# One attention phase, its softmax work dealt out anew among GpSimd, VectorE and ScalarE

### What does this kernel compute?

```python
def windowed_attention(q, k, v, k_ctx, v_ctx, sinks):
    # each query sees keys within +-128, all 256 context keys and a sink logit
    ...
    p = softmax_with_sink(jnp.concatenate([s_loc, s_ctx], axis=-1), sink)
    ...

def _diff_attention(dq, dk, dv, lam):
    s = jnp.einsum('bqhjd,bkhjd->bhjqk', dq, dk).astype(jnp.float32) * ATTN_SCALE
    p = jax.nn.softmax(s, axis=-1)
    a = (p[:, :, 0] - lam * p[:, :, 1]).astype(dv.dtype)
    return jnp.einsum('bhqk,bkhe->bqhe', a, dv)

def _gqa_attention(gq, gk, gv):
    s = jnp.einsum('bqhgd,bkhd->bhgqk', gq, gk).astype(jnp.float32) * ATTN_SCALE
    p = jax.nn.softmax(s, axis=-1).astype(gv.dtype)
    return jnp.einsum('bhgqk,bkhd->bqhgd', p, gv)
```

### What was edited?

GpSimd gets the multiplication of each single map by its inverse sum. VectorE keeps the peaks, the inverses and, for differential pairs, the mixing of the two maps; it now copies each turned map whole, 0 to `keys`. ScalarE keeps the exponentials and the copies of the outputs. The transposes wait for one semaphore of the copies where there were two, and for a separate one where the map is a mixed one.

```diff
@@ -709,17 +709,18 @@
     N = len(pairs)
     sides = [1 if pr["diff"] else 2 for pr in pairs]
     turns = np.cumsum(sides).tolist()
-    wide = np.cumsum([n * (pr["keys"] > 512) for n, pr in zip(sides, pairs)]).tolist()
     with core.phase(name) as ph:
         prob = ph.sb("prob", [P, 4, T + 8])
         prob_t = ph.sb("prob_t", [P, 4, T])
         shift = ph.sb("shift", [P, 4])
         sums = ph.sb("sums", [P, 4])
         inv = ph.sb("inverse", [P, 4])
-        s_done, peak_ready, p_ready, prob_ready, t_done, pt_act, pt_dve, o_done, o_out, vec_link = (
-            ph.sem("scores_done"), ph.sem("peak_ready"), ph.sem("exp_done"), ph.sem("probs_ready"),
-            ph.sem("turned"), ph.sem("pt_scalar"), ph.sem("pt_vector"), ph.sem("out_done"),
-            ph.sem("out_copied"), ph.sem("vec_link"))
+        s_done, peak_ready, p_ready, inv_ready, first_ready, prob_ready, t_done, pt_ready, o_done, o_out, \
+            vec_link = (
+            ph.sem("scores_done"), ph.sem("peak_ready"), ph.sem("exp_done"), ph.sem("inverse_ready"),
+            ph.sem("first_map_ready"), ph.sem("probs_ready"), ph.sem("turned"), ph.sem("turned_copied"),
+            ph.sem("out_done"), ph.sem("out_copied"), ph.sem("vec_link"))
+        mixed_ready = ph.sem("difference_ready")
         block = ph.block()
 
         def scores(i):
@@ -731,9 +732,7 @@
 
             return turns[p] - sides[p] + i + 1
 
-        def wides(p, i):
-
-            return wide[p] - (sides[p] - i - 1) * (pairs[p]["keys"] > 512)
+        firsts = np.cumsum([pr["diff"] for pr in pairs]).tolist()
 
         def columns(p):
             return pairs[p]["keys"] + masked
@@ -773,12 +772,12 @@
                                          skip_group_check=True).then_inc(s_done, 1)
 
             def transpose(p, i):
-                pe.wait_ge(prob_ready, turn(p, i))
+                if pairs[p]["diff"]:
+                    pe.wait_ge(mixed_ready, firsts[p])
+                else:
+                    pe.wait_ge(prob_ready, turn(p, i) - firsts[p])
                 if turn(p, i) > 1:
-                    pe.wait_ge(pt_act, turn(p, i) - 1)
-                    before = wides(p, i) - (pairs[p]["keys"] > 512)
-                    if before:
-                        pe.wait_ge(pt_dve, before)
+                    pe.wait_ge(pt_ready, turn(p, i) - 1)
                 for t in range(pairs[p]["keys"] // P):
                     ins = nc.tensor.transpose(flat_t[:, t * P:(t + 1) * P],
                                               prob[:, 2 * (p % 2) + i, t * P:(t + 1) * P], core.c("ident"))
@@ -787,9 +786,7 @@
             def values(p):
                 pr = pairs[p]
                 tiles = pr["keys"] // P
-                pe.wait_ge(pt_act, turns[p])
-                if wide[p]:
-                    pe.wait_ge(pt_dve, wide[p])
+                pe.wait_ge(pt_ready, turns[p])
                 if p >= 2:
                     pe.wait_ge(o_out, p - 1)
                 w = P // sides[p]
@@ -822,26 +819,25 @@
                 nc.scalar.activation(prob[:, b, 0:n], scores(i)[:, 0:n], ACT.Exp, bias=shift[:, b:b + 1],
                                      accum_out=sums[:, b:b + 1]).then_inc(p_ready, 1)
 
-            def copy_turned(p, i):
-                n = min(pairs[p]["keys"], 512)
-                act.wait_ge(t_done, turn(p, i))
-                if p >= 2:
-                    act.wait_ge(o_done, turns[p - 2])
-                nc.scalar.activation(prob_t[:, 2 * (p % 2) + i, 0:n], flat_t[:, 0:n], ACT.Copy) \
-                    .then_inc(pt_act, 1)
-
             for p in range(N + 2):
-                if 0 <= p - 1 < N:
-                    copy_turned(p - 1, 0)
                 if p < N:
                     exponential(p, 0)
                     exponential(p, 1)
-                if 0 <= p - 1 < N and sides[p - 1] == 2:
-                    copy_turned(p - 1, 1)
                 if p >= 2:
                     act.wait_ge(o_done, turns[p - 2])
                     nc.scalar.activation(pairs[p - 2]["out"], ps[:, 6 + p % 2, 0:P], ACT.Copy) \
                         .then_inc(o_out, 1)
+
+        @block.gpsimd
+        def _(pool):
+            for p in range(N):
+                keys = pairs[p]["keys"]
+                for i in range(sides[p]):
+                    b = 2 * (p % 2) + i
+                    pool.wait_ge(inv_ready, turn(p, i))
+                    nc.gpsimd.tensor_scalar(prob[:, b, 0:keys], prob[:, b, 0:keys], inv[:, b:b + 1], None,
+                                            ALU.mult) \
+                        .then_inc(first_ready if pairs[p]["diff"] else prob_ready, 1)
 
         @block.vector
         def _(dve):
@@ -853,43 +849,38 @@
                 nc.vector.tensor_reduce(shift[:, b:b + 1], scores(i)[:, 0:columns(p)], AX.X, ALU.max,
                                         negate=True).then_inc(peak_ready, 1)
 
-            def normalise(p, i):
+            def inverse(p, i):
                 keys, b = pairs[p]["keys"], 2 * (p % 2) + i
                 dve.wait_ge(p_ready, 2 * p + i + 1)
-                link(nc.vector.reciprocal(inv[:, b:b + 1], sums[:, b:b + 1]))
+                ins = nc.vector.reciprocal(inv[:, b:b + 1], sums[:, b:b + 1])
                 if i == 0 or not pairs[p]["diff"]:
-                    ins = nc.vector.tensor_scalar(prob[:, b, 0:keys], prob[:, b, 0:keys], inv[:, b:b + 1],
-                                                  None, ALU.mult)
-                    if pairs[p]["diff"]:
-                        link(ins)
-                        return
-                else:
-                    link(nc.vector.tensor_scalar(inv[:, b:b + 1], inv[:, b:b + 1], neg_lambda, None,
-                                                 ALU.mult))
-                    ins = nc.vector.scalar_tensor_tensor(prob[:, b - 1, 0:keys], prob[:, b, 0:keys],
-                                                         inv[:, b:b + 1], prob[:, b - 1, 0:keys],
-                                                         ALU.mult, ALU.add)
-                ins.then_inc(prob_ready, 1)
+                    ins.then_inc(inv_ready, 1)
+                    return
+                link(ins)
+                link(nc.vector.tensor_scalar(inv[:, b:b + 1], inv[:, b:b + 1], neg_lambda, None, ALU.mult))
+                dve.wait_ge(first_ready, firsts[p])
+                nc.vector.scalar_tensor_tensor(prob[:, b - 1, 0:keys], prob[:, b, 0:keys], inv[:, b:b + 1],
+                                               prob[:, b - 1, 0:keys], ALU.mult, ALU.add) \
+                    .then_inc(mixed_ready, 1)
 
             def copy_turned(p, i):
                 keys = pairs[p]["keys"]
-                if keys > 512:
-                    dve.wait_ge(t_done, turn(p, i))
-                    if p >= 2:
-                        dve.wait_ge(o_done, turns[p - 2])
-                    nc.vector.tensor_copy(prob_t[:, 2 * (p % 2) + i, 512:keys], flat_t[:, 512:keys]) \
-                        .then_inc(pt_dve, 1)
+                dve.wait_ge(t_done, turn(p, i))
+                if p >= 2:
+                    dve.wait_ge(o_done, turns[p - 2])
+                nc.vector.tensor_copy(prob_t[:, 2 * (p % 2) + i, 0:keys], flat_t[:, 0:keys]) \
+                    .then_inc(pt_ready, 1)
 
             for p in range(N + 1):
                 if p >= 1:
-                    normalise(p - 1, 1)
+                    inverse(p - 1, 1)
                 if p < N:
                     peak(p, 0)
                     peak(p, 1)
                 if p >= 1:
                     copy_turned(p - 1, 0)
                 if p < N:
-                    normalise(p, 0)
+                    inverse(p, 0)
                 if p >= 1 and sides[p - 1] == 2:
                     copy_turned(p - 1, 1)
```

### Where does the old version spend its time?

The page is one execution under the profiler, slowest core; times in us unless marked ns, Lnnn a source line. Parts: engine busy times, 40 slices in busy tenths (PEclk is TensorE's granted clock), DMA queues, the critical chain, the costliest instruction groups (busy, mean ns, idle before and its releaser), DMA issues. The chain is left out here.

```text
span 4925.8 us, 44244 instructions
## 1 busy us (share of the span) xinstructions
PE 4385.4 (89%) x17071; PEld 2789.3 (57%) x17071; DVE 1477.2 (30%) x2558; ACT 820.8 (17%) x1552; POOL 574.4 (12%) x471
## 2 busy tenths in 40 slices
PE   7977869999978996889989699997898789997997
PEld 4555457777744753655545355554473454445886
DVE  0345210110021005833430233334000853404334
ACT  1023211111111003520010200001101440012001
POOL 0000010000000002000101043321000100103442
PEclk9989969999989997999999899999899999998999
DMA  7100049899954110011111111111611002221221
GB/s 272 57 30 14 35 185 335 330 338 330 336 209 158 52 43 13 1 36 51 48 36 58 34 52 60 60 52 51 205 52 64 1 19 77 71 68 59 86 86 52
DMA packets 80457, 506.47 MB, mean 103 GB/s; under 512 B 9044, under 2 KB 10532, under 8 KB 27300
## 3 DMA queue, kind: packets, MB, share of 16 engines
q1 hardware_dynamic: 69524, 465.90, 27.0%
q0 software_dynamic: 6160, 21.50, 1.1%
q10 hardware_dynamic: 4608, 16.78, 0.8%
HBM read 478.96 MB, written 25.19 MB: 102 GB/s over the span
## 5 line engine op out<-in xcount | busy, mean ns | idle before, releaser
L487 PE MATMUL ps<-h2b,weight_ring 128*128 128x384 f32 (+1 forms) x2736 | 986.8, 520 | 44.2 <-PEq L228 44.2
L487 PEld LDWEIGHTS ps<-h2b,weight_ring 128*128 128x128 f32 x2736 | 523.4, 192 | 496.8 <-issue 242.7
L1639 PE MATMUL ps<-experts_weights,experts_x_turned 128*128 128x256 f32 x2048 | 455.1, 381 | 1.1 <-DVE experts_x_turned L1700 1.1
L1639 PEld LDWEIGHTS ps<-experts_weights,experts_x_turned 128*128 128x128 f32 x2048 | 388.4, 191 | 66.6 <-issue 16.3
L487 PE MATMUL ps<-projected,weight_ring 128*128 128x384 f32 (+1 forms) x672 | 251.1, 521 | 0.0
L1652 PE MATMUL ps<-experts_weights,experts_hidden_turned 128*128 128x512 f32 x512 | 225.0, 592 | 0.0
L1923 DVE SCALAR_TENSOR_TENSOR projected<-projected,sb_vectors 128x497 f32<-128x497 f32 (+26 forms) x270 | 198.8, 799 | 0.5
L311 PE MATMUL ps<-weight_ring,mod_silu_c 128*48 128x256 f32 x768 | 171.2, 387 | 30.6 <-ACT mod_silu_c L299 30.6
L487 PEld LDWEIGHTS ps<-projected,weight_ring 128*128 128x128 f32 x672 | 127.7, 190 | 112.9 <-issue 53.6
L2133 PE MATMUL ps<-h2b,weight_ring 128*128 128x384 f32 (+1 forms) x512 | 152.1, 441 | 23.6 <-PEq L228 23.6
L759 PE MATMUL ps<-projected 64*128 64x256 f32 (+1 forms) x576 | 120.2, 534 | 55.0 <-ACT attention_prob L822 50.7
(11 more groups left out here) (503 smaller groups left out, 5689.5 us busy)
## 6 DMA issues: line engine op xcount, KB each, us to landing
weight_ring<-w_stream SPq DMA_DIRECT2D x218, 1024.0 KB, 4.9
experts_weights<-w_moe SPq DMA_DIRECT2D x192, 1024.0 KB, 6.7
slot_out<-experts_down_out ACTq DMA_DIRECT2D x32, 512.0 KB, 8.8
weight_ring<-w_stream SPq DMA_DIRECT2D x16, 512.0 KB, 4.4
weight_ring<-w_stream SPq DMA_DIRECT2D x16, 384.0 KB, 4.4
slot_out<-sb_constants SPq DMA_DIRECT2D x8, 512.0 KB, 11.0
sb_x_all<-xT SPq DMA_DIRECT2D x1, 3072.0 KB, 18.4
tokens<-h_tokens SPq DMA_DIRECT2D x1, 2048.0 KB, 7.1
```

The lines of the kernel that those rows point to most:

```text
L487: ins = nc.tensor.matmul(core.ps[:, 2 * slot + half, 0:n], w_of(k), h_of(k)[:, a:a + n], start=(first and k == 0), stop=(last and k == chu ...
L1639: ins = nc.tensor.matmul(ps[:, bank, 0:HALF_F], x_t[:, k, :], w[:, k, :], start=(k == 0), stop=(k == KD - 1))
```

### How fast was the old version?

| what | us |
|---|---|
| median of three runs | 4928.94 |
| the profiled execution, its own time | 4927.91 |
| its span in the profile | 4925.8 |
| PE busy over the span | 4385.4 (89%) |
| DVE busy | 1477.2 (30%) |
| ACT busy | 820.8 (17%) |
| POOL busy | 574.4 (12%) |
| the 103 us that hold the windowed pairs (437 to 540): PE, DVE, ACT, POOL busy | 93.56, 49.02, 43.77, 0.00 |
| the 47 us with the 256-key pairs (1908 to 1955): the same | 34.93, 29.68, 24.05, 0.00 |
| the 158 us with the 768-key pairs of the second phase (1955 to 2113): the same | 134.21, 132.89, 90.23, 0.00 |
| the 155 us with those of the third phase (3855 to 4010): the same | 132.06, 128.31, 88.00, 0.00 |

### What happened to the run time?

New time over old: 1.0065, so slower.

The changed kernel took 4960.83 us (median of 4 runs, 4959.53 to 4961.51) against 4928.22 us of the kernel before beside it (4 runs, 4925.55 to 4932.25). The ratio is 1.0065, with a 95% interval of 1.0048 to 1.0083: 32.6 us slower. The span of its profiled execution was 4958.8 us.

The account below looks back on a forecast made before the run. No engine full: the loop of scores, two peaks, two exponentials sets 768-key pairs at about 4.9 us, VectorE close behind. Grouped 18 plus differential 13 minus windowed 7 gives 24 us more: 4954 us, range 4935 to 4980.

Parts of the forecast that it names:

- the ring through GpSimd: 768-key differential pairs: VectorE's peaks, copy, inverse, GpSimd's multiplication and mixing follow one another in 5.3 us against 4.9.
- The differential term: 768-key differential pairs: GpSimd's multiplication at 1.05 us makes each step 0.4 us longer, 13 us more for 32 pairs.
- the forecast's own rule: Differential pairs: a GpSimd multiplication of 1.5 us instead of 1.05 would add 14 us to the forecast time.
- The grouped term: 768-key grouped pairs: second transpose waits for the wide copy, next scores behind it, 0.58 us each, 18 us for 32.
- The windowed term: Windowed pairs: scores start earlier, no longer behind the exponential that ScalarE's copy delayed, 0.45 us less each, 7 for 16.
- The 256-key pairs: Attention pairs with 256 keys: the change was forecast to alter their time by about nothing.
- The strongest way to the other side: Wide copies hide beneath exponentials starting 0.3 us earlier in 64 pairs; with the windowed gain, 4903 us; faster given 0.04.

### Why the forecast held: the ring through GpSimd was foreseen, the closeness of the sum was luck

**Main cause.** The change put GpSimd's multiplication between VectorE's inverse and its mixing of the two maps of a differential pair. It takes 2.20 us for 768 columns where VectorE took 0.62, and VectorE sits idle for 1.85 us of each differential step of 768 keys that follows another one. With that one multiplication put back on VectorE, and the rest of the change kept, the kernel took 4930.6 us against 4960.8: 30.2 of the 32.6 us. With the copies of the turned maps shared between ScalarE and VectorE again instead, it took 4972.1, so VectorE's wide copies are not the cause. With the same multiplication in a form that takes GpSimd 1.47 us it took 4937.3.

**Time and sign.** The forecast was 4954 us (4935 to 4980), the time 4960.8. (Its terms, 24 us on 4929, sum to 4953.) It was right that GpSimd would lengthen the ring of the differential pairs and the wide copy that of the grouped ones. But it put 18 us on the grouped pairs and 13 on the differential ones, where their steady steps show 6 and 36. The two errors have opposite signs, and that the sum is only 7 us off is luck. An estimate from the measured ring shows it: with the 1.05 us that the forecast took for GpSimd, the differential step would be 6.09 less 1.15, or 4.94 us, no longer than before the change, and the loss would be next to nothing, below the stated range.

**The differential term was mis-sized.** The forecast said that VectorE would become a closed ring of peaks, copy, inverse, GpSimd's multiplication and mixing, with GpSimd at 1.05 us, "in the middle" of 0.62 and 1.47, for a ring of 5.3 us and 13 us in all. The ring was there; the 1.05 was not. The bound of 1.47 came from a GpSimd product of two tensors, and it was taken for granted that one tensor and a scalar per partition would not take longer. It took 2.20 us, the ring 6.09, and the differential steps cost about 4.5 us in each group of four, 36 us over the eight groups by their steady steps. (The two stretches of 768-key pairs grew by 36.7 us with the 6 us of the grouped pairs in them, as the first steps of a phase were slow before the change as well: its second and third steps took 6.85 and 5.49 us in the third phase, against 6.10 and 6.09 after.) As the ring was 0.79 us longer than forecast for a GpSimd operation 1.15 longer, the rest of it had been put 0.36 too high. Three quarters of that are records of neighbouring operations on VectorE that overlap by 0.09 each at three places (the mixing of 1.02 us starts at 2098.68, the next peaks at 2099.61); the rest is that the inverse and the handovers, put at 0.45 us, took 0.36 (0.25 to GpSimd's start and 0.11 behind its end). With the same multiplication written as a product of two tensors, GpSimd took 1.47 us per operation and the kernel 4937.3 us in all, where the forecast's own rule (14 us more at 1.5) would have given 4968.

The Trainium skill's page "GPSIMD Engine Reference", section "Engine selection", says that GpSimd is about twice as slow as VectorE for operations with two inputs, and roughly at line rate for one input. The trace disagrees for a multiplication by a scalar per partition, which has one tensor as input: at 768 columns GpSimd took 3.6 times VectorE's 0.62 us, and from 256 to 768 columns the time rose from 0.92 to 2.20 us, 2.5 ns a column, while the product of two tensors rose from 0.61 to 1.47, 1.67 ns a column. For two inputs the product of 768 columns took GpSimd 1.47 us and VectorE, for a product of two tensors of that shape elsewhere in the kernel, 0.96, so the ratio here is 1.5. By the page, as an estimate, a one-input form near VectorE's 0.62 us would have made the forecast's 1.05 even high; the measurement decides.

The Trainium skill's page "Perfetto Trace Analysis", section "GPSIMD Engine Instruction", warns that a GpSimd span in a profile is unreliable and that starts of operations in a row are the better measure. Here both agree: two in a row took 4.38 us from the first start to the last end and four 8.89, so their starts lie 2.18 and 2.23 us apart for spans of 2.20, and VectorE's mixing starts 0.11 us behind the end of the span.

**The grouped term was too high.** The forecast said that the second transpose would start 0.58 us later, the next scores behind it, in all 32 pairs: 18 us. The transpose did start 0.53 us later. But before the change the scores had waited for the second exponential a little after the transpose (0.92 us from its start), and after it they follow at once (0.78), so the step rose by 0.38. It rose only in three of four steps: in the fourth the pair before is a differential one, with a single turned map and no second transpose, and there the exponential, free of ScalarE's copy, shortened the step by 0.39, from 4.89 to 4.50. Three times 0.38 less 0.39 is 0.75 us for each group, or 6 us for the eight.

**The windowed term** was 4.5 us of gain where 7 were forecast. The steady steps gained 0.4 us as forecast, but the second step of the phase took 0.93 longer (7.42 for 6.49). In it the granted TensorE clock stood at 0.50 from 448.5 to 451 us, its lower level of 1.2 GHz, where it had been 1.00 before the change, and the twelve products of the scores took 2.51 us for 1.35. Ahead of that stretch TensorE had waited 1.02 us for VectorE's copy. It was the same with no GpSimd multiplication in these phases (7.42 us, clock 0.52), and not with the copies shared again (6.50 us, clock 1.00), so it was seen only with the wide copies. That an early step would run at the lower clock was no part of the forecast.

**The 256-key pairs** were put at nothing and gained 4.3 us. The granted TensorE clock over them was 0.75 before and 0.80 after. Over all kernels run here the stretch is shorter where the clock was higher (50.5 us at 0.66, 47.3 at 0.75, 43.0 at 0.80, 40.8 to 41.9 at 0.84 to 0.88), so part of that gain may be the clock; the runs do not part the clock from the shorter waits.

**The strongest way to the other side** was that VectorE's wide copies hide beneath the exponentials, which start 0.3 us earlier, for 4903 us. The exponentials did start 0.32 us earlier (0.98 us behind the peaks for 1.30). With the wide copies as the only part of the change kept, the kernel took 4931.2 us, no loss that can be told from zero. But they brought no gain either, as the steps with two of them on VectorE rose to 5.31 and 6.01 us. GpSimd's handover was missing from that picture.

**Left over.** The four stretches sum to 28 of the 32.6 us. Some 3.2 more lie between the last peaks and the first matrix product of the next phase, 1.6 us longer in each of the two later attention phases. There nothing hides GpSimd even for a grouped pair: TensorE's transpose of the last pair waits 1.43 us for GpSimd's multiplication. About 1.4 us are not assigned.

### What carries over to other kernels?

An engine that is idle is free only for work that nobody waits for: GpSimd's multiplication, up to 2.2 us long, cost nothing for the grouped and windowed maps (4930.6 us with them on GpSimd, 4931.2 with them on VectorE), and 30 us for the differential ones, where VectorE needs the product at once. Before work is moved, write down the ring of handovers that it enters, and count the new operation in it at its length on the new engine, in exactly the form that it will have. Count the steps that a term acts in by kind, too, since here a quarter of the grouped steps had no second transpose. And when a sum comes out near, compare its terms one by one, since two of them were off here by 12 and by 23 us.

### What did the runs show of the hardware that was not expected?

- GpSimd multiplied 128x768 float32 by a scalar per partition in 2.20 us, but by the same column repeated as a second tensor in 1.47 us. For 256 columns it was 0.92 and 0.61.
- These multiplications hardly varied (2.20 to 2.21 us at 768 columns), alone or beside a busy VectorE. But all that VectorE did beside them were its copies and reductions from PSUM and its inverses of one column; none of its multiplications or mixings of whole maps ran at the same time, so these rows say nothing on two engines that both work between SBUF and SBUF.
- Other rows of the same trace do. GpSimd's product of two 128x768 tensors in the normalisations around the attention phases took 1.47 us with VectorE idle, and 1.52, 1.91 and 2.03 us when VectorE's own product of two SBUF tensors was still running for the first 0.20, 0.59 and 0.71 us of it. VectorE's took 0.96 us each time. So the later of the two seems to wait for the earlier one; no run here varied it by itself.
- VectorE's copy of 768 columns from PSUM took 0.95 us, its reduction of as many 0.95 and its multiplication from and to SBUF 0.62.
